# Weights and ada matrix laid out in memory as contiguous 512-KB tiles in the order of use

## The chip, the cores and the metric

One Trainium2 chip, all 8 cores, one launch. Every core runs the same program on its own copy of the inputs in device memory; it computes 128 of the 1024 rows of the output. The metric is the device time of the slowest core, in microseconds, the median of several runs. What `kernel()` does to the inputs on the host before the launch is not timed.

## The reference, cut to what matters

One residual block with 1024 tokens of width 1024, in fp32:

```
mod = c @ w_ada + b_ada                      # 1024 x 6144; six rows: shift, scale, gate, twice
h = modulate(rmsnorm(x, g_mix), sh1, sc1)
proj = h @ w_in                              # 1024 x 3080: q,k,v of 8 stick-breaking heads,
                                             # q,k,v of 8 forgetting heads, 8 forget logits
o_sb, o_fx = stick_breaking(...), forgetting_attention(...)
gates = sigmoid(h @ w_gate + b_gate)         # 1024 x 2048
merged = g_sb * (o_sb @ w_out_sb) + g_fx * (o_fx @ w_out_fox)
x = x + gt1 * (merged @ w_o)
h = modulate(rmsnorm(x, g_mlp), sh2, sc2)
u = square(relu(h @ w_ff1 + b_ff1))          # 1024 x 4096
x = x + gt2 * (u @ w_ff2 + b_ff2)            # 4096 x 1024
return rmsnorm(x, g_final)
```

## The kernel before, in words

Keys and values are computed for all 1024 tokens on every core, all else for the core's own 128 rows. Each matrix product is done with operands split into a high and a low half in fp32r: three matmuls (`three`, L461 to L463) take the place of one.

**Weights come in quarters**: 120 tiles of 128 partitions x 1024 fp32, 512 KB each, in the fixed order of `ORDER`: values, keys k0 to k7 (one quarter for each pair of heads), queries, the gates g0 to g3, the two branch outputs, w_o, and 32 quarters each of w_ff1 and w_ff2. SP alone loads them, in that order, into a ring of 6 slots, later 14 (`slot_of`); `load_quarter` (L340 to L347) waits for the counter `w_used`, which TensorE raises as it finishes a quarter, and issues one DMA (L346). For each quarter ScalarE then writes the high half (`hi_quarters`, L919), VectorE the low half (`lo_quarters`, L1310; POOL three early ones), and TensorE waits for the low half. All three engines take the quarters in order, at places in their programs that are written out by hand between their other work.

What differs is the source pattern of the DMA (`quarter_source`):

- a quarter of keys (8 of them) is 128 columns of w_in at 8 row blocks: 8 pieces of 512 bytes for each partition
- values, queries, gates, w_o, w_ff1 and w_ff2 (104 quarters) are 512 columns at 2 row blocks: 2 pieces of 2 KB. The rows of the matrices are 12,320 bytes (w_in), 8 KB (w_gate), 4 KB (w_o, w_ff2) and 16 KB (w_ff1) apart
- the branch outputs w_out_sb and w_out_fox (8 quarters) are whole rows, 4 KB for each partition

**The ada matrix** comes in 40 tiles of the same size, 4 KB for each partition at rows 24 KB apart. The 8 of the first scale go through SP at the start and through TensorE (`scale1_tile`, L527). The other 32 are issued by POOL (L404, L410, L424) into small rings, each when VectorE has used the tile before it in its slot (`ada_used`); VectorE multiplies each by its entry of c and adds (L1287, L1290), and after eight TensorE sums over partitions (`mod_sums`, L477). The last 24 (`load_late`) are interleaved with the fox values, the fox queries and k4. POOL also loads rows for the end (b_ff2, g_final), ScalarE the bias rows of the gates and of the MLP, both spread over 128 partitions.

x is loaded by SP at the start in eight tiles that are contiguous 512-KB pieces in memory.

**Order around the places that the prediction speaks of.** VectorE: `late_steps(12, 16)`, the low halves of quarters 26 and 27 (third and fourth of the fox queries) and 28 (k4), the shift, `late_steps(16, 20)`, then the low half of k4's product. TensorE: fox values, fox queries, `mod_sums`, `keys(4, 0)`, `keys(4, 1)`, gate 2, scores. In the MLP, for each chunk of 512 hidden columns (4 quarters): VectorE has four low halves, the bias (L1728), the activation (L1730) and the low half of the chunk before (L1716).

Of the kernel before, what the change touches and what calls it, by code (L numbers as in the profile page):

```python
# [37 lines left out]
PAIRS = HEADS // 2  # L38
# [44 lines left out]
def slot_of(i):  # L83
    if i < GROWS:
        return i % SLOTS
    if i < GROWS + MORE:
        return SLOTS + i - GROWS
    return slot_of(i - SLOTS - MORE)


def used_before(i):

    if i < GROWS:
        return i - SLOTS + 1
# [14 lines left out]
def build_block(nc, x, x_own, c, w_ada, b_ada, g_mix, w_in, b_f, w_gate, b_gate, w_out_sb, w_out_fox,
                w_o, g_mlp, w_ff1, b_ff1, w_ff2, b_ff2, g_final, own_pos, key_pos, f_sign, out):  # L110

    tiles_of = lambda w: w.rearrange("l (k p) n -> p (l k) n", p=P)
    ada_t, in_t, gate_t, wo_t, ff1_t = map(tiles_of, (w_ada, w_in, w_gate, w_o, w_ff1))
    osb_t, ofx_t, ff2_t = map(tiles_of, (w_out_sb, w_out_fox, w_ff2))
    rows_of = lambda v: v.rearrange("l (r q) -> (l r) q", q=P)
    spread = lambda v, n0, n: v.rearrange("l d -> (l d)")[n0:n0 + n].partition_broadcast(P)
    fparts_dram = nc.dram_tensor("fparts_dram", [HEADS, 3, T], BF16, kind="Internal").ap()

    def quarter_source(i):

        for name, n in reversed(ORDER):
            if i >= FIRST[name]:
                j = i - FIRST[name]
                break
        if name[0] == "k":
            p = int(name[1])
            col = D_MIX + P * p if p < PAIRS else 4 * D_MIX + P * (p - PAIRS)
            return in_t[:, :, col:col + P]
        if name in ("v_sb", "q_sb", "v_fx", "q_fx"):
            col = {"q_sb": 0, "v_sb": 2, "q_fx": 3, "v_fx": 5}[name] * D_MIX  # L130
            return in_t[:, 2 * j:2 * j + 2, col:col + D_MIX]
        if name[0] == "g":
            col = int(name[1]) * HALF
            return gate_t[:, 2 * j:2 * j + 2, col:col + HALF]
        if name in ("out_sb", "out_fx"):
            return (osb_t if name == "out_sb" else ofx_t)[:, j:j + 1, :]

        w, pairs = {"wo": (wo_t, KT // 2), "ff1": (ff1_t, KT // 2), "ff2": (ff2_t, D_FF // P // 2)}[name]
        return w[:, 2 * (j % pairs):2 * (j % pairs) + 2, HALF * (j // pairs):HALF * (j // pairs) + HALF]
# [19 lines left out]
    w_f_raw = at("w_f_raw", R_V + 9 * KB + KB // 2, [P, KT, HEADS], F32)  # L159
# [17 lines left out]
    w_raw = [at(f"w_raw{s}", o, [P, D], F32) for s, o in enumerate(spots)]  # L177
# [78 lines left out]
    with ExitStack() as ctx:  # L256
# [6 lines left out]
        ada_in = [sem(f"ada_in{k}") for k in range(KT)]  # L263
# [3 lines left out]
        w_loaded = [sem(f"w_loaded{s}") for s in range(SLOTS + MORE)]  # L267
# [67 lines left out]
        @block.sync  # L335
        def _(sp):
            def load_x(t):
                dst, src = (x_in[:, t, :], x[t]) if t < TB else (xo_in[:, :], x_own)
                sp.dma_start(dst, src).then_inc(x_loaded[t], 16)

            def load_quarter(i):

                if used_before(i) > 0:
                    sp.wait_ge(w_used, used_before(i))
                src = quarter_source(i)
                sp.dma_start(w_raw[slot_of(i)][:, :].rearrange("p (k n) -> p k n", k=src.shape[1]), src  # L346
                             ).then_inc(w_loaded[slot_of(i)], 16)  # L347

            for r, v in ((ROW_C, c), (ROW_GMIX, g_mix), (ROW_BADA, b_ada), (ROW_GMLP, g_mlp)):
                src = rows_of(v)  # L350
                sp.dma_start(pack[r:r + src.shape[0], :], src).then_inc(pack_loaded, 16)
            for k in range(KT):
                if k == KT // 2:
                    load_x(0)
                sp.dma_start(ada_first[:, k, :], ada_t[:, k, D * SC1:D * SC1 + D]).then_inc(ada_in[k], 16)
            load_quarter(0)
            load_quarter(1)
            load_x(1)
            load_quarter(2)
            load_quarter(3)  # L360
            for t in X_ORDER[2:]:
                load_x(t)
            for dst, src in ((own_col[:, :], own_pos), (key_row[:, :], spread(key_pos, 0, HALF)),
                             (q_f_raw[:, :], f_sign), (bf_col[:, :], b_f.rearrange("l h -> h l")),
                             (w_f_raw[:, :, :], in_t[:, :, 6 * D_MIX:6 * D_MIX + HEADS])):
                sp.dma_start(dst, src).then_inc(small_loaded, 16)
            for i in range(4, FIRST["ff1"] + SLOTS + MORE):
                load_quarter(i)
            for i in range(FIRST["ff1"] + SLOTS + MORE, QUARTERS):
                load_quarter(i)  # L370

# [6 lines left out]
        def _(pool):  # L378
            g = nc.gpsimd
# [19 lines left out]
            for k in range(KT):  # L399
                if k >= ADA_SLOTS:  # L400
                    pool.wait_ge(ada_used, k - ADA_SLOTS + 1)
                else:
                    pool.wait_ge(x_loaded[3 + k], 16)
                g.dma_start(ada_ring[k % ADA_SLOTS][:, :], ada_t[:, k, D * SH1:D * SH1 + D]  # L404
                            ).then_inc(ada_loaded[k % ADA_SLOTS], 16)

            def load_mid(k):

                pool.wait_ge(ada_used, KT + k - MID_SLOTS + 1 if k >= MID_SLOTS else KT)
                g.dma_start(ada_mid[k % MID_SLOTS][:, :], ada_t[:, k, D * GT1:D * GT1 + D]  # L410
                            ).then_inc(ada_mid_loaded[k % MID_SLOTS], 16)

            def load_late(n):

                if n < LATE_SLOTS:

                    pool.wait_ge(wT_copied, 3 * PAIRS)
                    pool.wait_ge(probs_turned, 3 * PAIRS)
                    if n == LATE_SLOTS - 1:
                        pool.wait_ge(av_done, PAIRS)  # L420
                else:
                    pool.wait_ge(ada_used, 2 * KT + n - LATE_SLOTS + 1)
                col = D * LATE_MODS[n // KT]
# [850 lines left out]
        def _(dve):  # L1274
# [525 lines left out]
```

## Time and profile before

| | |
|---|---|
| runs (3) | 517.52 us median, 517.45 to 518.37 |
| the profiled execution | 520.48 us, with a span of 518.7 us on its slowest core, core 7 |
| spans of the 8 cores | 499.1 to 518.7 us |
| bytes through DMA on core 7 | 98.86 MB, 191 GB/s over the span |
| DMA queues | q1 is SP's, q0 is POOL's, q10 is ScalarE's |

The span is the time from the first to the last instruction of one core in the profiled execution. Busy times of TensorE are of modelled ends. "Busy" on an engine doesn't count the time in which it waits for a semaphore.

In the windows, DMA share is the mean busy share of the core's 16 DMA engines (it can pass 1.00 a little, since it is cut at the edges), and the last number is the rate in GB/s of that core alone.

### The profile page before, as it was taken

Reading aid. Unit: us, or ns where it says so; the run is one execution under the profiler, and the core shown is the slowest. Engines: PE = TensorE matmul, PEld = TensorE weight load, DVE = VectorE, ACT = ScalarE, POOL = GpSimd, SP = SyncE. Lnnn points to the kernel's source line nnn. Section 1 sums busy time; section 2 is a strip of 40 time slices with the busy share of each in tenths; the row PEclk is TensorE's granted clock in tenths of the full one; section 3 lists DMA queues with packets and bytes.
Section 4 is the critical chain, followed back from the end, with each engine's and each line's share of the span. In section 5 each row is a group of like instructions: output and inputs, shape, how many; then the busy total and the mean of one; then the engine's idle time right before and its main releaser. Section 6 shows DMA issues by size and latency. Waiting matters only on the chain.

```text
span 518.7 us, 5921 instructions; the slowest of 8 cores (499.1 to 518.7 us)
## 1 busy us (share of the span) xinstructions
PE 471.3 (91%) x2351; PEld 390.6 (75%) x2351; DVE 334.4 (64%) x414; ACT 245.9 (47%) x339; POOL 34.6 (7%) x61
## 2 busy tenths in 40 slices
PE   4999999998999999999499999996977996979995
PEld 4998888886888877788377778775757775757895
DVE  0024699966766684297348534448469996989994
ACT  0329762856525630610224333347276754666681
POOL 1014011000100002012110000000000000000000
PEclk9999999999999999999869799999989798999998
DMA  6999341659533377328995210149599999999951
GB/s 180 296 314 212 119 138 44 179 137 259 136 83 81 82 182 249 117 77 251 276 335 170 97 40 1 40 117 366 165 294 286 237 261 270 302 317 281 371 222 40
DMA packets 49991, 98.86 MB, mean 191 GB/s; under 512 B 4426, under 2 KB 12696, under 8 KB 49964
## 3 DMA queue, kind: packets, MB, share of 16 engines
q1 hardware_dynamic: 41820, 72.43, 47.0%
q0 software_dynamic: 6272, 22.65, 14.7%
q10 hardware_dynamic: 1872, 3.41, 2.5%
q8 instruction: 18, 0.29, 0.2%
q14 instruction: 9, 0.07, 0.1%
HBM read 97.90 MB, written 0.57 MB: 190 GB/s over the span
## 4 chain that ended last, share of the span: by engine, by line
PE 67%; DMA 13%; DVE 10%; ACT 7%; issue 2%; SPq 0%; DVEq 0%; ACTq 0%
PE ps L461 17%; PE ps L463 16%; PE ps L462 16%; DMA w_raw<-w_ff 6%; PE ps L527 5%; DMA w_raw<-w_in 5%; PE ps L646 4%; DVE w_lo L1310 4%; ACT w_hi L919 2%; PE ps L632 2%; ACT sq_junk L950 1%; PE ps L477 1%; DMA ada_first<-w_ada 1%; DMA w_raw<-w_gate 1%; DVE ada_sum L1290 1%
## 5 line engine op out<-in xcount | busy, mean ns | idle before, releaser
L1310 DVE TENSOR_TENSOR w_lo<-w_raw,w_hi 128x1024 fp32r<-128x1024 f32 x117 | 138.8, 1220 | 35.3 <-ACT w_hi L919 33.6
L919 ACT ACTIVATE w_hi<-w_raw 128x1024 fp32r<-128x1024 f32 x120 | 124.3, 1057 | 68.5 <-DMA w_raw<-w_ff 31.2
L461 PE MATMUL ps<-w_hi,h_hi 128*128 128x512 f32 x192 | 78.6, 409 | 1.7 <-DVE w_lo L1310 1.1
L463 PE MATMUL ps<-w_hi,h_lo 128*128 128x512 f32 x192 | 76.3, 397 | 0.0
L462 PE MATMUL ps<-w_lo,h_hi 128*128 128x512 f32 x192 | 76.1, 396 | 0.0
L461 PE MATMUL ps<-h_hi,w_hi 128*128 128x512 f32 x128 | 53.0, 414 | 1.0 <-DVE w_lo L1310 1.0
L462 PE MATMUL ps<-h_lo,w_hi 128*128 128x512 f32 x128 | 51.8, 405 | 0.0
L463 PE MATMUL ps<-h_hi,w_lo 128*128 128x512 f32 x128 | 51.7, 404 | 0.0
L461 PEld LDWEIGHTS ps<-w_hi,h_hi 128*128 128x128 f32 x192 | 36.9, 192 | 10.4 <-DVE w_lo L1310 2.0
L463 PEld LDWEIGHTS ps<-w_hi,h_lo 128*128 128x128 f32 x192 | 36.8, 192 | 8.2
L462 PEld LDWEIGHTS ps<-w_lo,h_hi 128*128 128x128 f32 x192 | 37.1, 193 | 7.1
L1050 ACT ACTIVATE k_hi<-ps 128x512 fp32r<-128x512 f32 x16 | 9.5, 596 | 57.9 <-PE ps L463 57.9
L1452 DVE TENSOR_TENSOR k_lo<-ps,k_hi 128x512 fp32r<-128x512 f32 x16 | 11.1, 691 | 37.3 <-ACT k_hi L1050 37.3
L1290 DVE SCALAR_TENSOR_TENSOR ada_sum<-ada_late,cols,ada_sum 128x1024 f32<-128x1024 f32 x21 | 27.0, 1284 | 6.4 <-DMA ada_late<-w_ada 4.7
L461 PE MATMUL ps<-w_hi,u_hi 128*128 128x256 f32 (+1 forms) x96 | 30.8, 320 | 0.0
L463 PE MATMUL ps<-w_hi,u_lo 128*128 128x256 f32 (+1 forms) x96 | 30.6, 319 | 0.0
L462 PE MATMUL ps<-w_lo,u_hi 128*128 128x256 f32 (+1 forms) x96 | 30.6, 318 | 0.0
L527 PE MATMUL ps<-cols,ada_first 128*128 128x1 f32 x128 | 27.5, 351 | 3.1 <-DMA ada_first<-w_ada 3.1
L461 PEld LDWEIGHTS ps<-h_hi,w_hi 128*128 128x128 f32 x128 | 25.4, 199 | 6.2 <-DVE w_lo L1310 1.1
L527 PEld LDWEIGHTS ps<-cols,ada_first 128*128 128x128 f32 x128 | 27.5, 333 | 3.2 <-DMA ada_first<-w_ada 3.2
L463 PEld LDWEIGHTS ps<-h_hi,w_lo 128*128 128x128 f32 x128 | 25.3, 198 | 5.6
L462 PEld LDWEIGHTS ps<-h_lo,w_hi 128*128 128x128 f32 x128 | 25.3, 198 | 5.2
(217 smaller groups left out, 775.4 us busy)
## 6 DMA issues: line engine op xcount, KB each, us to landing
w_raw<-w_ff SPq DMA_DIRECT2D x64, 512.0 KB, 12.6
w_raw<-w_in SPq DMA_DIRECT2D x24, 512.0 KB, 8.2
ada_late<-w_ada POOLq DMA_DIRECT2D x24, 512.0 KB, 6.8
w_raw<-w_gate SPq DMA_DIRECT2D x16, 512.0 KB, 7.8
ada_first<-w_ada SPq DMA_DIRECT2D x8, 512.0 KB, 11.4
x_in<-x SPq DMA_DIRECT2D x8, 512.0 KB, 16.9
ada_ring<-w_ada POOLq DMA_DIRECT2D x8, 512.0 KB, 5.4
ada_mid<-w_ada POOLq DMA_DIRECT2D x8, 512.0 KB, 5.4
```

Of the source, the lines that this page charges most:

```text
L461: pe.matmul(dst, a[0], b[0], start=start, stop=False)
L462: pe.matmul(dst, a[0], b[1], start=False, stop=False)
L463: return pe.matmul(dst, a[1], b[0], start=False, stop=stop)
L477: mm = pe.matmul(ps[:, bank, col + k:col + k + 1], sums[:, P * k:P * k + P], ones[:, 0:1], start=True, stop=True)
L527: mm = pe.matmul(ps[:, 1, n:n + 1], ada_first[:, k, P * n:P * n + P], cols[:, ROW_C + k:ROW_C + k + 1], start=False, stop=k == KT - 1, ski ...
L632: mm = pe.transpose(ps[:, bank, P * n:P * n + P], src[:, P * n:P * n + P], ident[:, :])
L646: mm = pe.matmul(ps[:, bank, P * e:P * e + P], v_nat[:, kb, P * (p % PAIRS):P * (p % PAIRS) + P], wT[:, kb if e else TB + kb, :], start=kb ...
L919: A(w_hi[s][:, :], w_raw[s][:, :], ACT.Copy).then_inc(w_hi_made, 1)
L1050: A(k_t[0][:, halves[hf]], ps[:, k_bank(p) + hf, :], ACT.Copy).then_inc(k_hi_made, 1)
L1290: V.scalar_tensor_tensor(out=dst[:, :], in0=tile, scalar=ck, in1=dst[:, :], op0=ALU.mult, op1=ALU.add).then_inc(ada_used, 1)
L1310: V.tensor_tensor(w_lo[s][:, :], w_raw[s][:, :], w_hi[s][:, :].bitcast(F32), ALU.subtract).then_inc(w_lo_dve, 1)
L1452: V.tensor_tensor(k_t[1][:, halves[hf]], ps[:, k_bank(p) + hf, :], k_t[0][:, halves[hf]].bitcast(F32), ALU.subtract).then_inc(k_copied, 1)
```

## The change

`kernel()` builds two new inputs on the host and hands them over in place of the seven weight matrices and of w_ada: `w_quarters`, shape 120 x 128 x 1024, which holds quarter i as one contiguous piece of 512 KB in the layout that its slot has in SBUF, and `ada_tiles`, 6 x 8 x 128 x 1024. The 8 forget columns of w_in go into a small `w_forget`, 128 x 8 x 8. In the kernel the source patterns are replaced; the destinations in SBUF, the waits, the queues and the order of all DMAs stay.

```diff
-    def quarter_source(i):
...
-        if name[0] == "k":
-            p = int(name[1])
-            col = D_MIX + P * p if p < PAIRS else 4 * D_MIX + P * (p - PAIRS)
-            return in_t[:, :, col:col + P]
...
                 if used_before(i) > 0:
                     sp.wait_ge(w_used, used_before(i))
-                src = quarter_source(i)
-                sp.dma_start(w_raw[slot_of(i)][:, :].rearrange("p (k n) -> p k n", k=src.shape[1]), src
-                             ).then_inc(w_loaded[slot_of(i)], 16)
+                sp.dma_start(w_raw[slot_of(i)][:, :], w_quarters[i]).then_inc(w_loaded[slot_of(i)], 16)
...
-                sp.dma_start(ada_first[:, k, :], ada_t[:, k, D * SC1:D * SC1 + D]).then_inc(ada_in[k], 16)
+                sp.dma_start(ada_first[:, k, :], ada_tiles[SC1, k]).then_inc(ada_in[k], 16)
...
-                             (w_f_raw[:, :, :], in_t[:, :, 6 * D_MIX:6 * D_MIX + HEADS])):
+                             (w_f_raw[:, :, :], w_forget)):
...
-                g.dma_start(ada_ring[k % ADA_SLOTS][:, :], ada_t[:, k, D * SH1:D * SH1 + D]
+                g.dma_start(ada_ring[k % ADA_SLOTS][:, :], ada_tiles[SH1, k]
...
-                g.dma_start(ada_mid[k % MID_SLOTS][:, :], ada_t[:, k, D * GT1:D * GT1 + D]
+                g.dma_start(ada_mid[k % MID_SLOTS][:, :], ada_tiles[GT1, k]
...
-                g.dma_start(ada_late[n % LATE_SLOTS][:, :], ada_t[:, n % KT, col:col + D]
+                g.dma_start(ada_late[n % LATE_SLOTS][:, :], ada_tiles[LATE_MODS[n // KT], n % KT]
...
+def weight_quarters(np, w_in, w_gate, w_out_sb, w_out_fox, w_o, w_ff1, w_ff2):
...
+    out = np.empty((QUARTERS, P, D), np.float32)
+    for name, n in ORDER:
+        for j in range(n):
...
+            out[FIRST[name] + j] = src.reshape(P, D)
+    return out
...
+    laid["ada_tiles"] = np.asarray(inputs["w_ada"])[0].reshape(KT, P, 6, D).transpose(2, 0, 1, 3)
+    laid["w_forget"] = np.asarray(inputs["w_in"])[0, :, 6 * D_MIX:].reshape(KT, P, HEADS).transpose(1, 0, 2)
```

The lines left out of `weight_quarters` pick the same columns and row blocks as `quarter_source` did.

## Rows read from the trace of the kernel before

**Rows 1.** The page, core 7: busy time, and the count of DMA packets

```profile
PE 471.3 (91%) x2351; PEld 390.6 (75%) x2351; DVE 334.4 (64%) x414; ACT 245.9 (47%) x339; POOL 34.6 (7%) x61
...
DMA packets 49991, 98.86 MB, mean 191 GB/s; under 512 B 4426, under 2 KB 12696, under 8 KB 49964
```

**Rows 2.** The chain of waits, core 7: start us, us, what

```profile
112.85 5.61 DMA w_raw<-w_gate
...
182.74 7.19 DMA w_raw<-w_in
...
244.36 17.39 DMA w_raw<-w_in
...
421.40 18.76 DMA w_raw<-w_ff
...
447.35 14.84 DMA w_raw<-w_ff
```

**Rows 3.** Windows, core 7: PE, PEld, DVE, ACT, POOL busy, PEclk, DMA share, GB/s

```profile
245.00:265.00 20.00, 12.44 (x46) 9.86 (x45) 8.32 (x9) 4.14 (x5) 2.14 (x4) 0.76 0.99 294
265.00:300.00 35.00, 34.24 (x134) 26.51 (x134) 21.38 (x25) 12.20 (x17) 2.11 (x4) 0.84 0.51 168
```

**Rows 4.** Timeline of TensorE, core 7: start, us, what [idle before]

```profile
252.45 0.79 PE L461 MATMUL ps<-w_hi,h1o_hi 128*128 128x512 f32 x1 [4.04 <-DVE w_lo L1310]
...
257.92 0.50 PE L461 MATMUL ps<-w_hi,h1o_hi 128*128 128x512 f32 x1 [2.54 <-DVE w_lo L1310]
...
264.14 0.80 PE L461 MATMUL ps<-h_hi,w_hi 128*128 128x512 f32 x1 [0.97 <-DVE w_lo L1310]
```

**Rows 5.** DMA queues, core 7, 250 to 258 us: packets, MB, share of 16 engines

```profile
q0 software_dynamic: 469, 1.73, 77.2%
q1 hardware_dynamic: 503, 0.35, 20.3%
```

**Rows 6.** Windows with both cores loading: first two of core 7, then core 6

```profile
24.00:32.00 8.00, 8.00 (x40) 8.00 (x40) 1.23 (x1) 2.11 (x2) 2.35 (x1) 1.00 0.98 317
400.00:480.00 80.00, 67.17 (x290) 52.93 (x289) 70.57 (x82) 50.33 (x60) 1.05 (x2) 0.94 0.96 277
...
24.00:32.00 8.00, 8.00 (x39) 8.00 (x40) 1.23 (x1) 2.12 (x2) 2.35 (x1) 1.00 1.00 322
400.00:480.00 80.00, 76.92 (x393) 63.81 (x392) 76.39 (x78) 55.89 (x60) 0.00 (x0) 1.00 1.00 329
```

**Rows 7.** VectorE's groups by shape, core 7, 400 to 480 us

```profile
L1310 DVE TENSOR_TENSOR w_lo<-w_raw,w_hi 128x1024 fp32r<-128x1024 f32 x43 | 50.4, 1219 | 7.6 <-ACT w_hi L919 7.4
L1730 DVE SCALAR_TENSOR_TENSOR u_nat<-u_nat 128x512 f32<-128x512 f32 x8 | 5.5, 692 | 0.3
```

**Rows 8.** DMA of core 7, 120 to 126 us, quarters k1 to k3 alone

```profile
DMA packets 2900, 1.52 MB, mean 253 GB/s; under 512 B 41, under 2 KB 2864, under 8 KB 2900
```

**Rows 9.** DMA, 354 to 359 us: core 7, and below it core 6

```profile
DMA packets 674, 2.03 MB, mean 407 GB/s; under 512 B 68, under 2 KB 68, under 8 KB 674
...
DMA packets 59, 0.11 MB, mean 22 GB/s; under 512 B 6, under 2 KB 6, under 8 KB 59
```

**Rows 10.** Windows, 480 to 495 us: core 7, and below it core 6

```profile
480.00:495.00 15.00, 15.00 (x91) 13.40 (x90) 13.71 (x13) 10.10 (x10) 0.00 (x0) 1.00 1.03 375
...
480.00:495.00 15.00, 12.63 (x103) 12.15 (x101) 11.52 (x16) 8.05 (x13) 0.00 (x0) 1.00 0.17 59
```

**Rows 11.** The tile w_f_raw, core 7: its first reader

```profile
L1016 ACT ACTIVATE w_f<-w_f_raw x1: 242/242/242, 100.5 to 100.5; 128x64 fp32r<-128x64 f32 x1
```

**Rows 12.** The cores: span and granted clock

```profile
core 3: 515.1 us, clock 0.968
```

**Rows 13.** The page, core 7: DMA queues over the whole span, packets, MB, share

```profile
q1 hardware_dynamic: 41820, 72.43, 47.0%
q0 software_dynamic: 6272, 22.65, 14.7%
```

**Rows 14.** Timeline of POOL, core 7: its issue of a late ada tile

```profile
245.17 0.55 POOL L424 DMA_DIRECT2D ada_late<-w_ada  x1 [2.71 <-DVE ada_sum L1290]
```

More of the change, by code:

```diff
@@ L106, in lo_count, with build_block @@
     return sum(1 for j in range(i + 1) if lo_on_pool(j) == lo_on_pool(i))
[L109 to L114, printed above, removed]
+def build_block(nc, x, x_own, c, ada_tiles, b_ada, g_mix, w_quarters, w_forget, b_f, b_gate, g_mlp, b_ff1, b_ff2,
+                g_final, own_pos, key_pos, f_sign, out):
     rows_of = lambda v: v.rearrange("l (r q) -> (l r) q", q=P)
@@ L117, in build_block @@
     fparts_dram = nc.dram_tensor("fparts_dram", [HEADS, 3, T], BF16, kind="Internal").ap()
-    def quarter_source(i):
[L121 to L124, printed above, removed]
-        if name[0] == "k":
-            p = int(name[1])
-            col = D_MIX + P * p if p < PAIRS else 4 * D_MIX + P * (p - PAIRS)
-            return in_t[:, :, col:col + P]
[L129 to L139, printed above, removed]
     KB = 1024
@@ L422, in load_late @@
                     pool.wait_ge(ada_used, 2 * KT + n - LATE_SLOTS + 1)
-                col = D * LATE_MODS[n // KT]
-                g.dma_start(ada_late[n % LATE_SLOTS][:, :], ada_t[:, n % KT, col:col + D]
+                g.dma_start(ada_late[n % LATE_SLOTS][:, :], ada_tiles[LATE_MODS[n // KT], n % KT]
                             ).then_inc(ada_late_loaded[n % LATE_SLOTS], 16)
@@ L1763, in _ @@
                                    in1=row_gfin[:, halves[1]], op0=ALU.mult, op1=ALU.mult).then_inc(out_made, 1)
-_SHARED = ["c", "w_ada", "b_ada", "g_mix", "w_in", "b_f", "w_gate", "b_gate", "w_out_sb", "w_out_fox",
-           "w_o", "g_mlp", "w_ff1", "b_ff1", "w_ff2", "b_ff2", "g_final"]
+_SHARED = ["c", "ada_tiles", "b_ada", "g_mix", "w_quarters", "w_forget", "b_f", "b_gate", "g_mlp", "b_ff1", "b_ff2",
+           "g_final"]
+def weight_quarters(np, w_in, w_gate, w_out_sb, w_out_fox, w_o, w_ff1, w_ff2):
+    tiles = lambda w: np.asarray(w)[0].reshape(-1, P, w.shape[2]).transpose(1, 0, 2)
+    in_t, gate_t, osb_t, ofx_t, wo_t, ff1_t, ff2_t = map(tiles, (w_in, w_gate, w_out_sb, w_out_fox, w_o, w_ff1, w_ff2))
+    out = np.empty((QUARTERS, P, D), np.float32)
+    for name, n in ORDER:
+        for j in range(n):
+            if name[0] == "k":
+                p = int(name[1])
+                col = D_MIX + P * p if p < PAIRS else 4 * D_MIX + P * (p - PAIRS)
+                src = in_t[:, :, col:col + P]
+            elif name in ("v_sb", "q_sb", "v_fx", "q_fx"):
+                col = {"q_sb": 0, "v_sb": 2, "q_fx": 3, "v_fx": 5}[name] * D_MIX
+                src = in_t[:, 2 * j:2 * j + 2, col:col + D_MIX]
+            elif name[0] == "g":
+                col = int(name[1]) * HALF
+                src = gate_t[:, 2 * j:2 * j + 2, col:col + HALF]
+            elif name in ("out_sb", "out_fx"):
+                src = (osb_t if name == "out_sb" else ofx_t)[:, j:j + 1, :]
+            else:
+                w, pairs = {"wo": (wo_t, KT // 2), "ff1": (ff1_t, KT // 2), "ff2": (ff2_t, D_FF // P // 2)}[name]
+                src = w[:, 2 * (j % pairs):2 * (j % pairs) + 2, HALF * (j // pairs):HALF * (j // pairs) + HALF]
+            out[FIRST[name] + j] = src.reshape(P, D)
+    return out
 def kernel(**inputs):
@@ L1775 @@
     x = np.asarray(inputs["x"]).reshape(2 * CORES, QH, D)
-    shared = {name: np.ascontiguousarray(inputs[name]) for name in _SHARED}
+    laid = dict(inputs)
+    laid["w_quarters"] = weight_quarters(np, *[inputs[n] for n in ("w_in", "w_gate", "w_out_sb", "w_out_fox", "w_o",
+                                                                   "w_ff1", "w_ff2")])
+    laid["ada_tiles"] = np.asarray(inputs["w_ada"])[0].reshape(KT, P, 6, D).transpose(2, 0, 1, 3)
+    laid["w_forget"] = np.asarray(inputs["w_in"])[0, :, 6 * D_MIX:].reshape(KT, P, HEADS).transpose(1, 0, 2)
+    shared = {name: np.ascontiguousarray(laid[name]) for name in _SHARED}
     shared["x"] = x.reshape(TB, P, D)
```

## The prediction

> **What bounds the kernel now.** I read the totals first [rows 1]: on the slowest core TensorE is busy 91% of the span, VectorE 64%. Second, the chain of waits [rows 2]: next to matmuls it holds five transfers of weights, 5.61, 7.19, 17.39, 18.76 and 14.84 us from issue to landing, 63.8 us together. Each is a transit, not a stall: other work lay beside most of it. What the stalls cost is read in the windows. Two places matter.
>
> **Place A, 245 to 265 us.** TensorE is busy 12.44 of 20 us, so it idles 7.56 us, and its granted clock is 0.76 there and 0.84 in the 35 us behind, part of the time at 1.2 instead of 2.4 GHz [rows 3]. The idle splits into 4.04 us before the third tile of the fox queries, 2.54 us before the fourth and 0.97 us before the tile of keys k4 [rows 4], each behind VectorE's low half of that tile, which follows ScalarE's high half and the landing by some 2.4 us. k4 was issued at 244.36 us and took 17.39 us [rows 2]. Between 250 and 258 us SP's queue q1 moved 503 packets with 0.35 MB and POOL's q0, the ada tiles, 469 packets with 1.73 MB [rows 5]: packet for packet the queues had about equal turns, but SP's, mostly 512-byte rows of k4, carried 0.7 KB each and POOL's 3.7 KB.
>
> **Place B, 400 to 480 us**, the first MLP product and the start of the second. Core 7 loads 277 GB/s at a DMA share of 0.96 and TensorE idles 12.8 us; core 6, with the same program, gets 329 GB/s and idles 3.1 us [rows 6]. VectorE is the next limit: four quarters cost it 4 x 1.22 for the low halves and about 0.69 each for bias, activation and the hidden low half, 6.95 us for 2.10 MB, which is 302 GB/s [rows 7]. So a faster supply stops paying there soon.
>
> **The change part by part.**
>
> *Tiles of keys* (eight): 1024 packets of 512 bytes become 128 of 4 KB. Alone on the engines such tiles ran at 253 GB/s [rows 8], against 407 GB/s for a stretch that begins with whole 4-KB rows of w_out_fox and goes over to w_o [rows 9]: 0.524 MB takes 2.07 us, then 1.29 us. That alone is 0.8 us a tile. The larger effect is the turns: with 4-KB packets on both queues SP would get half of the 261 GB/s of that window instead of a sixth, 1.04 MB in 8 us where it got 0.35 MB [rows 5]. I expect k4 to land near 255 us instead of 261.8, and the fourth query tile, now 2-KB packets against 4-KB ones, 3 us earlier. The third tile moves least, as POOL's earlier tiles stand ahead of it: I leave 2.6 us of its 4.04 us idle. So A gives 7.56 - 2.6 = **5 us**; bounds 7.6 us (all the idle) and a loss of 1 us (POOL's tiles now late, see the rivals).
>
> *Clock.* The fall comes after the idle of A: if the shorter idle spares core 7 the 0.84 of 265 to 300 us [rows 3], 34.24 x 0.16 = 5.5 us come back; if not, nothing. I take **2 us**, nearer to nothing, since the 2.6 us of idle stay in front of it.
>
> *Two-kilobyte tiles* (104 of 120 quarters): 256 packets become 128, at whole-tile contiguity. With core 6 nearly idle (59 GB/s) core 7 loaded 2-KB rows of w_ff at 375 GB/s [rows 10], against the 407 GB/s above, when core 6 moved 22 GB/s [rows 9]: 9% more. With both cores loading, 24 to 32 us is mostly x, already contiguous 512-KB tiles: 317 + 322 = 639 GB/s; 400 to 480 us is w_ff: 277 + 329 = 606 GB/s [rows 6]. That is 5% more. Between 5 and 9 I take 7: the 80 us of B at 7% more are 80 - 80/1.07 = **5 us**. Bounds: nothing, and 12.83 - 3.08 = 9.75 us (core 6's pace). VectorE's cover fits: it is busy 70.6 of 80 us on core 7 and 76.4 on core 6, so 5.8 us until it is as full as there.
>
> The HBM Reference of the Trainium skill (Specifications (TRN2)) puts a core at about 358 GB/s with both cores of a pair streaming. By it B would run at VectorE's pace and give its full bound; the trace does not agree, with 277 and 329 GB/s in B and 317 and 322 early on.
>
> *Other transfers on the chain*: a g0 quarter and a v_fx quarter, 5.61 + 7.19 = 12.8 us of transit [rows 2]. At 7% that is 0.9 us; part of each is start and completion, so **0.5 us**; bounds 0 and 2 us. The ada tiles had 4-KB rows before, only their pitch changes (24 KB to 4 KB): nothing, bound within the same 2 us. The forget column's 1024 packets of 32 bytes become 128 of 256; it is issued near 31 us and first read at 100.5 us [rows 11], so nothing, under the x stage and the first value products. The eight w_out quarters were whole 4-KB rows already: nothing. No instruction is added, moved or removed on any engine, and no wait; SP issues the same 120 DMAs in the same order. What is laid out is laid out before the launch.
>
> **Sum.** 5 + 2 + 5 + 0.5 = 12.5 us. The profiled execution took 520.48 us, 1.8 more than its span of 518.7, and 3.0 more than the median 517.52; the sum takes it to 508.0, and the median to 505.0. Core 3 (515.1) [rows 12] is the next slowest; the same program gives it the same two places, so it should come down too. The bounds add to 24.9 us less (7.6 + 5.5 + 9.8 + 2) and 1 us more.
>
> **Rivals.**
>
> *Only the keys gain* (0.24). B stays as it is, because what is short there is what both cores draw on, whatever the packets. For it: over the whole run q0, nearly all 4-KB packets, takes 14.7% for 22.65 MB and q1, mostly 2 KB, 47.0% for 72.43 MB, 0.65% per MB both [rows 13]. Against: the 639 beside the 606. Time: 517.5 - 5 - 1 - 0.5 = 511.
>
> *Supply ceases to bind* (0.18). Every core runs B at core 6's pace or better, VectorE at 302 GB/s, and place A loses its idle: 517.5 - 7 - 2 - 9 - 1 = 498.5. For it: the 1.10 between 407 and 375, and core 6. Against: core 6 gets 329 partly because core 7 gets 277.
>
> *Nothing moves* (0.06). The Trainium skill's page DMA: Bandwidth & Descriptors (Specifications) names 512 bytes as the least transfer for line rate; by it even k4 was at full rate. In this kernel that would mean that the landing of k4 is set by the bytes queued ahead of it, and B by bytes alone: 517.5. The rows speak against it, 253 to 407 GB/s [rows 8, 9].
>
> *Slower: the contiguous tile crowds the memory* (0.07). All 16 engines then read within one 512-KB piece, where they now spread over 2 MB of w_ff1, and the rate with both cores loading falls. Place: B, which is 80 us at 277 GB/s; each 1% less costs 0.8 us. It decides from 10% (the 7.5 us of A and the clock gone); at 17% it ends at 517.5 - 7.5 + 13.5 = 523.5. Against: x has this very layout and moves 317 GB/s beside 322.
>
> A smaller counter-effect stands inside the forecast: with equal turns the ada tiles 16 to 19, of which the first is issued at 245.17 us [rows 14], get 130 GB/s, 4 us each. VectorE needs them right behind k4's low half; if they came after 262 us they would hold the low halves of k4's product, up to 4 us, and A would shrink to 1.
>
> **How the numbers follow.** Forecast 0.45, only the keys 0.24, supply 0.18, nothing 0.06, slower 0.07. Faster by over 0.2% (1 us, about what a measurement of this kernel can tell from none) are the first three, 0.87; same 0.06; slower 0.07. The range of 498 to 514 leaves out the last two and the far end of the supply case.
>
> **What would show it.** Packets fall from 49,991 to about 28,600 (8 x 896, 104 x 128 and 896 fewer), those under 2 KB from 12,696 to some 3,600 [rows 1]. k4 lands within 13 us of its issue; TensorE idles under 4 us in A; the clock line there is 9s. In B each core moves 290 GB/s or more and idles under 9 us. If packets are fewer and B's rate is unchanged, the keys rival holds; if B's rate is above 320 on both cores, the supply one; if it is below 250, the slower one. If POOL's ada tiles stand on the chain near 260 us, A was given back.

## The result, and the profile after

The changed kernel takes 0.9742 of the time of before, with a 95% interval of 0.9697 to 0.9788. With the median of before, 517.65 us, that is 504.3 us. Two of its four executions fell in the chip's slower state, in which a part of the cores runs at a lower clock, and are left out here as such executions are in every ratio below; the other two took 504.04 and 506.87 us. The first is the profiled one, with a span of 502.2 us. A repeat with five executions (a1_changed) gave 0.9713, 0.9679 to 0.9747 (median 501.59 us). 505.0 us was forecast, 508.0 for the profiled execution.

The page after, of core 6, now the slowest:

```profile
PE 465.4 (93%) x2343; PEld 387.2 (77%) x2351; DVE 333.5 (66%) x414; ACT 246.1 (49%) x339; POOL 34.4 (7%) x61
...
PEclk9999999999999999999999899998899799899998
...
DMA packets 28615, 98.86 MB, mean 197 GB/s; under 512 B 3530, under 2 KB 3608, under 8 KB 28588
...
q1 hardware_dynamic: 20444, 72.43, 45.7%
q0 software_dynamic: 6272, 22.65, 14.7%
```

The bytes are those of [rows 1], the packets 21,376 fewer, all of them SP's: q0 still has 6272 [rows 13]. Busy times are near those of before, so what fell is idle time and time at the low clock.

The cores after, with span and granted clock:

```profile
core 2: 495.0 us, clock 0.982
...
core 6: 502.2 us, clock 0.972
core 7: 499.1 us, clock 0.978
```

The spans went from 499.1 to 518.7 us to 495.0 to 502.2: the mean fell by 12.6 us (511.2 to 498.6), the slowest core by 16.5. Core 7, the slowest before, gained 19.6. Part of that is the lot of one execution: over 23 executions of the kernel before, cores 6 and 7 averaged 508.5 and 513.0 us, where the profiled one had 499.1 and 518.7, and the mean over the cores was 510.7. The repeat of the change averaged 495.7 and 498.1 us on these two cores and 496.9 over all.

**Place A.** The windows of core 7 after (columns as in [rows 3]), with place B as the third:

```profile
245.00:265.00 20.00, 17.02 (x72) 13.85 (x72) 10.44 (x11) 7.97 (x11) 3.17 (x6) 0.83 0.98 325
265.00:300.00 35.00, 34.24 (x148) 25.84 (x147) 20.30 (x25) 11.49 (x18) 0.00 (x0) 0.90 0.43 140
400.00:480.00 80.00, 75.64 (x383) 62.31 (x382) 79.65 (x81) 59.44 (x63) 0.00 (x0) 1.00 0.99 334
```

TensorE idles 2.98 us in A instead of 7.56 [rows 3]. Of the three waits of [rows 4] one is left, in the timeline of TensorE after (start, us, what, idle before it):

```profile
249.11 0.79 PE L432 MATMUL ps<-w_hi,h1o_hi 128*128 128x512 f32 x1 [2.98 <-DVE w_lo L1281]
```

The DMA queues of core 7 after, 244 to 252 us, the answer to [rows 5] (packets, MB, share of 16 engines):

```profile
q1 hardware_dynamic: 453, 1.66, 69.7%
q0 software_dynamic: 228, 0.82, 31.4%
```

SP moved 1.66 MB in 8 us where it had moved 0.35, in fewer packets (453 for 503). Tile k4 was issued at 242.1 us and landed 10.6 us later instead of 17.4; over the eight cores 8.2 to 11.3 us instead of 13.4 to 17.4.

**Place B.** Core 6 after:

```profile
245.00:265.00 20.00, 16.62 (x77) 13.13 (x76) 11.49 (x13) 8.99 (x11) 2.64 (x5) 0.91 0.99 320
...
400.00:480.00 80.00, 72.81 (x355) 60.27 (x354) 73.96 (x76) 53.94 (x57) 0.00 (x0) 0.98 1.00 309
```

The pair loads 309 + 334 = 643 GB/s instead of 606 [rows 6], 6% more. On core 7 VectorE is busy 79.65 of the 80 us: there it has no room left. Little is left on TensorE either. It idles 4.36 us on core 7, always before work that waits for VectorE's activation, and 3.0 us or more on every core of every kernel with a ratio. The pair's lots have changed over, too: core 6, which had 329 GB/s before, now has 309. The chain of waits of core 6 (start us, us, what) still holds four transfers, the last in B; that of core 7 holds none in the MLP any more:

```profile
2.23 4.35 DMA ada_first<-ada_tiles
...
111.42 5.45 DMA w_raw<-w_quarters
...
240.28 8.78 DMA w_raw<-w_quarters
...
408.34 18.09 DMA w_raw<-w_quarters
```

On core 0 POOL's ada tiles, off the chain of core 7 before, are what is late in front of A (the same view):

```profile
228.98 7.05 DMA ada_late<-ada_tiles
237.63 8.07 DMA ada_late<-ada_tiles
```

**Where the time went.** I split each span at the moments at which `w_used` counts a quarter as done. "A" is from the end of quarter 24, the first of the fox queries, to that of quarter 28, k4, some 30 us long before; "B" is from quarter 59 to quarter 87, the rest of w_ff1. Times in us:

| | to 24 | A: to 28 | to 33 | to 59 | B: to 87 | to the end | span |
|---|---|---|---|---|---|---|---|
| before, mean of 8 cores | 245.4 | 28.9 | 25.4 | 107.2 | 50.4 | 54.0 | 511.2 |
| after, mean of 8 cores | 244.1 | 22.2 | 25.6 | 107.2 | 46.3 | 53.1 | 498.6 |
| before, core 7 | 247.1 | 31.1 | 26.4 | 108.1 | 51.5 | 54.5 | 518.7 |
| after, core 7 | 244.8 | 23.4 | 26.3 | 105.6 | 46.0 | 53.0 | 499.1 |

Of 12.6 us, A gives 6.7, B 4.1, the start 1.3, the end 0.9. In A the fall is idle time and clock together. In the window 245 to 270 us, mean of 8 cores, TensorE was busy 17.74 us at a clock of 0.79 and is now busy 21.77 at 0.94. Busy time times clock goes from 14.0 to 20.4 us of full-clock work, some 3.5 of the 6.4 from 4.03 us less idle and 3.0 from the clock (roughly, as the clock is that of the window and not of its busy time alone).

### The profile page after: what moved, and what is told of

Its sections match the earlier page's. It is cut to its first block, busy times and chain, and to the rows that moved or that the text cites. A ratio compares the mean times of both kernels' runs of the same rounds, so it can differ in the third digit from the quotient of the medians.

```text
span 502.2 us, 5913 instructions; the slowest of 8 cores (495.0 to 502.2 us)
## 1 busy us (share of the span) xinstructions
PE 465.4 (93%) x2343; PEld 387.2 (77%) x2351; DVE 333.5 (66%) x414; ACT 246.1 (49%) x339; POOL 34.4 (7%) x61
## 2 busy tenths in 40 slices
DMA packets 28615, 98.86 MB, mean 197 GB/s; under 512 B 3530, under 2 KB 3608, under 8 KB 28588
## 3 DMA queue, kind: packets, MB, share of 16 engines
q0 software_dynamic: 6272, 22.65, 14.7%
q10 hardware_dynamic: 1872, 3.41, 3.4%
## 4 chain that ended last, share of the span: by engine, by line
PE 75%; DVE 11%; DMA 7%; ACT 4%; issue 1%; SPq 0%; DVEq 0%; ACTq 0%
PE ps L432 19%; PE ps L434 18%; PE ps L433 18%; DVE w_lo L1281 7%; DMA w_raw<-w_quarters 6%; PE ps L498 5%; PE ps L617 5%; ACT w_hi L890 2%; PE ps L462 2%; PE ps L448 2%; PE ps L603 2%; DVE ada_sum L1261 1%; PE ps L492 1%; DMA ada_first<-ada_tiles 1%; PE ps L670 1%
## 5 line engine op out<-in xcount | busy, mean ns | idle before, releaser
L1281 DVE TENSOR_TENSOR w_lo<-w_raw,w_hi 128x1024 fp32r<-128x1024 f32 x117 | 138.1, 1220 | 24.2 <-ACT w_hi L890 23.8
L890 ACT ACTIVATE w_hi<-w_raw 128x1024 fp32r<-128x1024 f32 x120 | 124.1, 1057 | 51.5 <-DMA w_raw<-w_quarters 51.2
L432 PE MATMUL ps<-h_hi,w_hi 128*128 128x512 f32 x128 | 51.4, 402 | 0.0
L434 PE MATMUL ps<-h_hi,w_lo 128*128 128x512 f32 x128 | 50.6, 396 | 0.0
L433 PE MATMUL ps<-h_lo,w_hi 128*128 128x512 f32 x128 | 50.4, 394 | 0.0
```

Source lines behind the costliest of these rows:

```text
L432: pe.matmul(dst, a[0], b[0], start=start, stop=False)
L433: pe.matmul(dst, a[0], b[1], start=False, stop=False)
L434: return pe.matmul(dst, a[1], b[0], start=False, stop=stop)
L890: A(w_hi[s][:, :], w_raw[s][:, :], ACT.Copy).then_inc(w_hi_made, 1)
L1281: V.tensor_tensor(w_lo[s][:, :], w_raw[s][:, :], w_hi[s][:, :].bitcast(F32), ALU.subtract).then_inc(w_lo_dve, 1)
```

## The experiments

The theory after this result: what held SP's tiles up was the size of their packets beside POOL's 4-KB ones (A) and on their own (B), and the clock is a consequence of the idle. Its rivals: that contiguity counts (one 512-KB piece, not far rows); that the keys do it all; that the clock of the second stretch goes its own way.

The table gathers what follows. A and B are means of 8 cores, GB/s the mean over the cores from 400 to 480 us.

| kernel | ratio | interval | mean span | A | B | GB/s in B |
|---|---|---|---|---|---|---|
| before | 1 | | 511.2 | 28.9 | 50.4 | 297 |
| changed | 0.9742 | 0.9697–0.9788 | 498.6 | 22.2 | 46.3 | 322 |
| a1_changed | 0.9713 | 0.9679–0.9747 | 496.1 | 21.5 | 46.2 | 324 |
| a2_k4_only | 0.998 | 0.9956–1.0005 | 506.3 | 23.6 | 48.1 | 304 |
| a3_keys_only | 0.9975 | 0.9947–1.0003 | 506.4 | 24.8 | 48.9 | 305 |
| a4_all_but_keys | 0.9822 | 0.9785–0.9858 | 502.8 | 27.7 | 45.8 | 323 |
| c1_old_pieces | 0.9924 | 0.9892–0.9957 | 507.2 | 30.5 | 46.9 | 309 |
| c2_far_rows | 0.973 | 0.9695–0.9766 | 497.4 | 22.3 | 46.5 | 321 |
| c3_warm | 0.9673 | 0.9639–0.9707 | 495.8 | 21.1 | 45.3 | 325 |
| c4_warm_sums_later | 0.9635 | 0.9599–0.967 | 493.0 | 21.1 | 45.3 | 316 |

### One part of the change alone

**a1_changed** is the changed kernel again, beside the next three.

> The changed kernel once more, to have its ratio and its profile beside those of the parts. Both theories, packet size and contiguity: 0.974 of the kernel before, 0.970 to 0.979, and from quarter 24 used to quarter 28 used (k4) about 22 us on the mean of the cores, against 28.9 before.

It came out at 0.9713, with A at 21.5 us.

**a2_k4_only** is the kernel before with one quarter, k4, taken from a contiguous tile, and **a3_keys_only** the same with all eight keys; **a4_all_but_keys** is the changed kernel with the keys read from w_in as before.

```diff
-                src = quarter_source(i)
+                src = w_quarters[LAID.index(i)].unsqueeze(1) if i in LAID else quarter_source(i)
...
+LAID = [FIRST[n] + j for n, m in ORDER for j in range(m) if n == "k4"]       # a2
+LAID = [FIRST[n] + j for n, m in ORDER for j in range(m) if n[0] == "k"]     # a3
```

> One tile of 120, k4, as 4-KB rows in a contiguous piece, all else as before. Theory of turns (each queue's packets alternate, so k4's 512-byte rows lose against POOL's 4-KB ones): k4 lands 5 us or more earlier after its issue (17.4 us before, on core 7), the span from quarter 24 to 28 falls by 3 to 5 us, place B is unchanged, the kernel takes 0.991 to 0.995. Theory that bytes queued ahead set the landing: k4 saves its own 0.8 us at most and the kernel takes 0.998 to 1.000.

> All eight tiles of keys as contiguous 4-KB rows, the 104 quarters of 2-KB rows and the ada matrix as before. Theory of turns: as with k4 alone, within 1 us of it, since k5 to k7 land with room to spare: 0.990 to 0.995. If every shorter transfer counts, 8 x 0.8 us more: 0.982 to 0.985.

> The changed kernel with the eight tiles of keys read from w_in in pieces of 512 bytes, as before. My theory: B keeps its gain of 4 us and A keeps part, that of the fox queries, so 0.982 to 0.987; k4 again takes more than 14 us to land. If the keys are nothing: 0.974 as with the whole change. If they are all: 0.995 or more.

k4 alone takes the mean A from 28.9 to 23.6 us; the other seven keys add nothing (24.8). But the time hardly moves, 0.998 and 0.9975. Both lie outside what the theory of turns was given, 0.991 to 0.995 and 0.990 to 0.995, and a2 in the range of its rival, although k4 landed as the theory has it (on core 7 after 11.5 us instead of 17.4, on the even cores after 8.7 to 9.3). So the turns were right and their worth was not.

The gain of 4.9 us in the mean span of the profiled execution is too large a reading. Over all executions in the ratios, the mean over the cores and the slowest core take, in us:

| | executions | mean of cores | slowest core |
|---|---|---|---|
| before | 23 | 510.7 | 515.2 |
| a2_k4_only | 12 | 508.2 | 513.9 |
| a3_keys_only | 10 | 507.7 | 513.8 |
| a4_all_but_keys | 5 | 502.7 | 506.0 |
| a1_changed | 5 | 496.9 | 500.4 |

One place where A's gain is lost is the stretch behind it, from quarter 28 to 33, which takes 27.3 us in the mean of a2 and took 25.4 before. TensorE comes to the last sum over the ada tiles earlier and waits for VectorE's part of it, 1.0 to 2.9 us on six of the eight cores where it was 0.75 to 0.78 on all. On core 0 of a2:

```profile
277.50 2.24 PE L477 MATMUL ps<-ones,ada_sum 128*128 128x1 f32 x16 [2.94 <-DVE ada_sum L1290]
```

The other is the clock, on some cores. Core 3 of a2 shows it, beside core 1. TensorE's timeline of core 3, then of core 1:

```profile
251.06 0.50 PE L461 MATMUL ps<-w_hi,h1o_hi 128*128 128x512 f32 x1 [3.36 <-DVE w_lo L1310]
257.07 0.79 PE L461 MATMUL ps<-w_hi,h1o_hi 128*128 128x512 f32 x1 [3.41 <-DVE w_lo L1310]
...
251.45 0.79 PE L461 MATMUL ps<-w_hi,h1o_hi 128*128 128x512 f32 x1 [3.24 <-DVE w_lo L1310]
255.81 0.50 PE L461 MATMUL ps<-w_hi,h1o_hi 128*128 128x512 f32 x1 [1.44 <-DVE w_lo L1310]
```

and the window 255 to 270 us of the same two, core 3 first (columns as in [rows 3]):

```profile
255.00:270.00 15.00, 12.93 (x41) 10.93 (x42) 7.14 (x7) 3.47 (x4) 2.12 (x4) 0.55 1.00 314
...
255.00:270.00 15.00, 14.19 (x72) 12.07 (x73) 11.01 (x12) 6.28 (x8) 2.11 (x4) 1.00 1.02 348
```

Core 3 waits 3.41 us for the fourth fox query and then runs at a clock of 0.55, nearly all of it at 1.2 GHz. Core 1 waits 1.44 us and runs at 2.4. Their A is 31.0 and 23.8 us: 1.97 us more idle at this wait goes with 7.2 us. With the keys large, the fox queries in their 2-KB packets are what is late next, and on some cores they are late enough for the clock to fall: on core 3 of a2, and on cores 3, 5 and 7 of a3, where A takes 28.4 to 30.7 us. This isn't all that makes a core slow: cores 1, 4, 5 and 7 of a2 pass A in 21.1 to 23.9 us and still end at 507.7 to 511.1, where cores 0, 2 and 6 end near 499. Core 7 lost its time ahead of A (quarter 24 ends at 251.8 us), the others mostly from B on, which a2 leaves as it was.

a4 shows the other half. B is that of the changed kernel (45.8), but k4 takes 13.4 to 14.9 us, and TensorE of core 3 waits for it:

```profile
260.12 0.79 PE L440 MATMUL ps<-h_hi,w_hi 128*128 128x512 f32 x1 [5.05 <-DVE w_lo L1289]
```

A stays at 27.7 us, little under the 28.9 of before; the ratio, 0.9822, is at the edge of the range expected. So A needs both parts, the keys and the fox queries. By the table the keys alone give 3.0 us on the mean of the cores and all but the keys 8.0, 11.0 together, where the whole gives 13.8; on the slowest core it is 1.4 and 9.2 against 14.8. As ratios they are 0.25%, with an interval that reaches past nothing, and 1.8% alone, 2.6 to 2.9% together.

### Packet size or contiguity

Four kernels, b1 to b4, have no ratio. In their profiled executions most cores had a granted clock of 0.88 to 0.94 over the whole span, so only A, B and the rates are read of them. **b1_old_pieces** and **b2_far_rows** separate size from place. In the first, each quarter is one contiguous 512-KB piece, but is read in the pieces of before, 512 bytes and 2 KB, laid one behind the other. In the second the packets are 4 KB as in the change, but eight quarters lie interleaved, so that the rows of one are 32 KB apart.

```diff
 # old pieces
-                sp.dma_start(w_raw[slot_of(i)][:, :], w_quarters[i]).then_inc(w_loaded[slot_of(i)], 16)
+                n = pieces_of(i)
+                sp.dma_start(w_raw[slot_of(i)][:, :].rearrange("p (k n) -> p k n", k=n),
+                             w_quarters[i].rearrange("a b -> (a b)").rearrange("(k p n) -> p k n", k=n, p=P)
+                             ).then_inc(w_loaded[slot_of(i)], 16)
 # far rows
-                sp.dma_start(w_raw[slot_of(i)][:, :], w_quarters[i]).then_inc(w_loaded[slot_of(i)], 16)
+                sp.dma_start(w_raw[slot_of(i)][:, :], w_quarters[i // 8, :, i % 8, :]).then_inc(w_loaded[slot_of(i)], 16)
```

(`pieces_of` gives 8 for keys, 1 for the branch outputs, 2 for the rest. The host lays the quarters out to match.)

> Every quarter is one contiguous 512-KB piece, in the order of use, but inside it the pieces of a partition stand apart, so that packets keep their old sizes (512 bytes for keys, 2 KB for 104 quarters, 4 KB for 8). Theory of packet size: nothing of A is gained and little of B, 0.995 to 1.000, k4 takes 15 us or more to land. Theory of contiguity: all of the gain, 0.974.

> The mirror of it: 4-KB packets as in the changed kernel, but the rows of a quarter stand 32 KB apart (eight quarters share a 4-MB piece). Theory of packet size: all of the gain, 0.972 to 0.978. Theory of contiguity: A or B gives back its part, 0.985 or more; a half-way result, 0.978 to 0.985, would put B's share on contiguity.

The profiles gave A 31.0 us and 22.1, and B 47.5 and 46.1. The same two kernels ran again and have a ratio:

> Contiguous 512-KB pieces with packets of the old sizes, again, for a whole time. From its first look: quarters 24 to 28 took 31.0 us on the mean of the cores, the kernel before 28.9. Theory of packet size: A as before, k4 lands 15 us or more after its issue, the kernel takes 0.990 to 1.000. Theory of contiguity: 0.974 or less.

> 4-KB packets with the rows of a quarter 32 KB apart, again, for a whole time. Theory of packet size: 0.968 to 0.976, the same as the changed kernel. Theory of contiguity: 0.985 or more.

Far rows of 4 KB give all of the gain, 0.973. Contiguous tiles in small pieces give 0.9924, and nothing in A: 30.5 us, k4 15.3 to 19.0 us in transit. The timeline of TensorE on core 7 of c1 has all three waits back:

```profile
250.15 0.50 PE L440 MATMUL ps<-w_hi,h1o_hi 128*128 128x512 f32 x1 [3.21 <-DVE w_lo L1289]
...
253.76 0.80 PE L440 MATMUL ps<-w_hi,h1o_hi 128*128 128x512 f32 x1 [1.16 <-DVE w_lo L1289]
...
264.32 0.79 PE L440 MATMUL ps<-h_hi,w_hi 128*128 128x512 f32 x1 [4.42 <-DVE w_lo L1289]
```

They come to 8.79 us. On core 7 of c2 there are three shorter ones, 2.76 us together:

```profile
247.92 0.50 PE L432 MATMUL ps<-w_hi,h1o_hi 128*128 128x512 f32 x1 [1.93 <-DVE w_lo L1281]
...
250.10 0.49 PE L432 MATMUL ps<-w_hi,h1o_hi 128*128 128x512 f32 x1 [0.53 <-DVE w_lo L1281]
...
253.73 0.50 PE L432 MATMUL ps<-h_hi,w_hi 128*128 128x512 f32 x1 [0.30 <-DVE w_lo L1281]
```

The queues of core 7 of c1, 250 to 258 us:

```profile
q0 software_dynamic: 434, 1.57, 54.9%
q1 hardware_dynamic: 892, 1.01, 41.6%
```

SP has twice POOL's packets here and still fewer bytes.

For A this decides: it is the packets. For B it doesn't. Contiguous pieces of 2 KB (c1) take 46.9 us there at 309 GB/s, far rows of 4 KB (c2) 46.5 us at 321, and the old tiles 48.1 to 50.4 us at 297 to 305 (before, a2, a3). By the rate c1 stands nearer to the old tiles, by the time nearer to c2. So contiguity alone may give 2.2 us of B against the mean of the old tiles, 49.1, and how much of B's gain belongs to the size of the packets isn't shown.

**b3_mlp_only** lays only the 64 quarters of w_ff1 and w_ff2 as tiles (`LAID` of those two names, in the kernel before).

> Only the 64 quarters of w_ff1 and w_ff2 as contiguous 4-KB rows. My theory: A as before, B (quarter 59 used to 87 used, 50.4 us on the mean of the cores) falls to 46 to 47, the kernel takes 0.988 to 0.993. If B's rate is what two cores can draw, whatever the packets: 0.998 to 1.001.

A stayed at 28.6 us, as before; B was 47.3 us, 46.7 to 48.3 on every core, against 50.4 before, at the low clock named above. Three profiles with B's tiles in the old form gave 50.4, 48.1 and 48.9 us (before, a2, a3), the change and its repeat 46.3 and 46.2. So B is worth 2.9 us against their mean of 49.1 and 4.2 against the largest.

### VectorE as the bound of B

**b4_low_on_pool** gives POOL one low half in four from quarter 68 to quarter 92, seven in all, in the changed kernel, since VectorE was busy 79.65 of 80 us on core 7.

```diff
-LO_ON_POOL = (1, 2, 3)
+LO_EARLY = (1, 2, 3)
+LO_MLP = tuple(FIRST["ff1"] + AHEAD + 2 + 4 * n for n in range(7))
+LO_ON_POOL = LO_EARLY + LO_MLP
...
+            for i in LO_MLP:
+                lo_quarter(i)
```

> The changed kernel with one low half in four of the MLP's quarters, seven in all, moved from VectorE to POOL, which idles there. Tests whether VectorE is now what bounds B. If so: a chunk costs VectorE 5.7 us in place of 6.95 and the kernel takes 1 to 5 us less than the changed one (0.965 to 0.973 of before). If POOL's two-input subtraction of 2.4 us holds VectorE up for its own length: equal or slower, 0.974 to 0.985.

B became 52.5 us, against 46.1 of b2 at a clock as low. VectorE's groups on core 0, 400 to 470 us, in b4 (columns as in [rows 7]):

```profile
L1285 DVE TENSOR_TENSOR w_lo<-w_raw,w_hi 128x1024 fp32r<-128x1024 f32 x36 | 46.0, 1336 | 0.0
L1705 DVE SCALAR_TENSOR_TENSOR u_nat<-u_nat 128x512 f32<-128x512 f32 x8 | 12.9, 1614 | 0.3
```

and in the changed kernel:

```profile
L1281 DVE TENSOR_TENSOR w_lo<-w_raw,w_hi 128x1024 fp32r<-128x1024 f32 x45 | 52.5, 1220 | 2.5 <-ACT w_hi L890 2.4
L1701 DVE SCALAR_TENSOR_TENSOR u_nat<-u_nat 128x512 f32<-128x512 f32 x8 | 5.5, 692 | 0.3
```

The activation, which reads SBUF twice, takes 1614 ns in the mean instead of 692, and the low halves 1336 instead of 1220: 7.4 + 4.2 us more beside POOL's subtractions, of about 2.65 us each. The low halves read SBUF twice as well; the bias and the hidden low half, with one input in PSUM, keep their 0.68 us. The Trainium skill's page SBUF — State Buffer (SBUF: two separate sides) says that a VectorE operation with two SBUF inputs and a GpSimd operation that reads SBUF exclude each other for a whole instruction; these rows agree. Seven operations given away save 7 x 1.22 = 8.5 us of VectorE and cost it 11.6. That is 3 of the 6.4 us by which B grew; where the rest comes from isn't shown. As POOL got in VectorE's way, the run doesn't tell whether VectorE alone bounds B in the changed kernel.

### The clock

**c3_warm** keeps TensorE busy in the two waits for the fox queries, with 10 and 2 matmuls of 128x128 whose result nobody reads. **c4_warm_sums_later** also moves the last ada sum behind the first half of the next keys, as a wait of 0.75 to 0.78 us stood before it on every core of the changed kernel.

```diff
-            own_dense("q_fx", Q_BANKS[1])
-
...
+            own_dense("q_fx", Q_BANKS[1], 0, 4)
+            keep_warm(1, 10)
+            own_dense("q_fx", Q_BANKS[1], 4, 6)
+            keep_warm(1, 2)
+            own_dense("q_fx", Q_BANKS[1], 6, KT)
...
             scores(PAIRS)
-            pe.wait_ge(ada_used, 5 * KT)
-            mod_sums(MOD_BANKS[3], 0, ada_sum[3]).then_inc(mod_summed, 1)
             for p in range(PAIRS, 2 * PAIRS - 1):
                 keys(p + 1, 0)
+                if p == PAIRS:
+                    pe.wait_ge(ada_used, 5 * KT)
+                    mod_sums(MOD_BANKS[3], 0, ada_sum[3]).then_inc(mod_summed, 1)
                 keys(p + 1, 1)
```

(The first hunk is in both, the second in c4 alone. In the first, TensorE's two waits for the forget values, left out here, now stand ahead of the queries.)

> The changed kernel with 12 more matmuls of 128 x 128 on the identity into an idle PSUM bank, in the two waits of the fox queries. My theory of A: part of what the late tiles cost is that TensorE falls to 1.2 GHz behind its idle. If so no window from 245 to 270 us grants under 0.95, quarters 24 to 28 take 18 to 20 us in place of 22, and the kernel 0.962 to 0.968 of before. If the landings alone set A: 22 us and 0.971 or a little more.

> c3 with the last sum over the ada tiles moved behind the first half of k5's product, which covers TensorE's wait for VectorE's last ada tile (0.76 us before it in the changed kernel, on cores 3 and 7, and the clock at half behind it on core 7). Expected 0.5 to 2 us less than c3 where the clock falls, the same where it doesn't.

The windows of core 0 in c3:

```profile
245.00:270.00 25.00, 24.29 (x125) 20.27 (x124) 17.54 (x18) 10.58 (x14) 2.11 (x4) 1.00 0.98 326
270.00:300.00 30.00, 29.26 (x135) 22.36 (x134) 13.75 (x21) 11.06 (x18) 0.00 (x0) 0.89 0.27 75
```

and in c4 the second of them:

```profile
270.00:300.00 30.00, 30.00 (x154) 23.14 (x153) 16.37 (x25) 10.94 (x18) 0.00 (x0) 1.00 0.26 84
```

In c3 the mean clock from 245 to 270 us is 0.99 (changed kernel 0.94 and, in the repeat, 0.96), and A takes 21.1 us instead of 22.2 and 21.5. From 270 to 300 us it stays below 1, 0.92 in the mean. In c4 it is 1.00 there on all cores, TensorE is busy all 30 us, and the stretch from 28 to 33 falls from 25.4 to 22.3 us. So the two dips are separate: filling the waits of A leaves the second as it was, and the second goes when the last sum is moved. That the wait before the sum is what brings it on is argued only: c4 moves the sum itself as well, and behind the same wait of 0.76 us core 7 of the changed kernel fell to half the clock from 280 to 286 us while core 3 kept all of it.

c3's ratio lies in the range expected, but its mechanism was worth less than expected: A took 21.1 us and not 18 to 20, and over the executions in the ratios the mean of the cores is 496.8 us, as in the repeat of the change (496.9). Their intervals overlap. c4 is the fastest kernel of the study, 499.31 us, 0.9635: 3.65% below before, where the repeat of the change is 2.87% below it, with intervals that just stay apart, and 493.6 us in the mean of the cores.

## Why the prediction was right, and where its steps missed

**The total.** 505.0 against 504.3 (501.6 in the repeat): right in size, by a sum whose terms partly make up for each other. That is in part luck: the clock's 2 us came back in another place than was said, and 2.2 us came from the start and the end, where 0.5 was taken. The profiled execution was forecast at 508.0 and took 504.04, but the one before it, 520.48 us, was a long one of its kind (23 others took 515.13 to 520.08 us).

**Place A, 5 us, and the clock, 2 us.** A gave 6.7 us in the mean, 7.7 on core 7. The idle was judged rightly: it fell by 4.58 us on core 7, one wait of 2.98 us is left where I left 2.6, the third query tile being the one that moves least, and k4 landed at 252.7 us where I expected 255. *Clock* named the wrong place: its term was the 0.84 behind A, "if the shorter idle spares core 7 the 0.84 of 265 to 300 us", and there the clock went to 0.90 with the stretch from 28 to 33 unchanged (25.4, then 25.6 us in the mean). What came back lies inside A, 0.79 to 0.94, some 3 us. The later dip goes when the last ada sum is moved, as c4 shows, and the change doesn't touch that sum.

**Other transfers, 0.5 us.** The g0 quarter on the chain of core 7 went from 5.61 to 5.55 us; the v_fx quarter is no longer on it. With 0.9 us at the end, this term is as small as it was taken.

**What was to be counted.** 28,615 packets (28,600 forecast), 3608 under 2 KB (3600), k4 within 13 us of its issue, under 4 us of idle in A on core 7 (4.27 us on core 4): these came. The clock line has 9s in A on core 6, but core 7 had 0.83 there. No ada tile stands on the chain near 260 us; on core 0 two do before 246 us, so POOL's tiles did become what is late next, without giving A back.

**The turns.** The mechanism held in A: 4-KB packets for SP took k4 from 17.4 to 10.6 us, and c1 and c2 show that it is the packets. The Trainium skill's page DMA: Bandwidth & Descriptors (Queues, rings and completion order) says that an engine takes turns between queues packet by packet; 503 beside 469 packets [rows 5] agrees with equal turns. "Half" of the rate was too simple: after the change SP had 453 packets beside 228, in c1 892 beside 434. Why two to one and no longer one to one isn't settled; the number of tiles that each queue has waiting is one candidate, and wasn't tried.

**The keys as the part that matters in A.** Here the step failed that gave the rival "only the keys gain" 5 + 1 us. Keys alone are worth 0.25% on the slowest core, 1.3 us with an interval that reaches to nothing, and not 6.5. The rival kept A's 5 us whole, although the third and fourth query tiles keep their 2-KB packets in it, and didn't ask what a late one costs. If the fourth stays late, the clock can fall behind it: core 3 of a2 takes 7.2 us longer over A than core 1. And what A gains is in part lost behind it, 1.9 us in the mean of a2, as the ada sums are not ready. The prediction had a counter-effect of the ada tiles at k4's product; this one stands later, at the last sum. With the whole change 28 to 33 grew by 0.2 us only.

**Place B, 5 us.** Mis-sized by a little: 2.9 to 4.2 us in the mean, 5.5 on core 7. The mean rate rose by 7% against the three profiles with old tiles (322 over 302 GB/s), which is the 7% that I took, but I took it for core 7, which rose from 277 to 334 GB/s while core 6 fell from 329 to 309; the time fell by 6 to 8%. The 7% was put on whole 4-KB rows; c1 leaves open how much of it is contiguity. Every core passed 290 GB/s and idles at most 7.2 us. VectorE is full on core 7 at 334 GB/s, more than the 302 that I gave as its pace; that pace was of the chunks of the first product, and the window has some of the second in it. So the rival in which supply ceases to bind comes near on core 7 and not on core 6, whose chain keeps an 18-us transfer. The HBM Reference of the Trainium skill (Specifications (TRN2)) has about 358 GB/s for each of two streaming cores; this pair reaches 309 and 334 with VectorE as a second limit on one of them, so that no run here tests that figure.

**The ada tiles: nothing.** Wrong by up to 1.3 us, within the bound of 2. Of the kernels with a ratio, all with ada tiles reach the end of quarter 24 at 243.9 to 244.2 us in the mean, all with w_ada at 245.4 to 245.6. The first ada transfer on the chain took 6.12 us in the mean of the four odd cores before and 4.80 after, on the even ones 4.2 both times. By the end of quarter 0 the odd cores are 1.3 us ahead and the even 0.1, by the end of quarter 24 it is 2.2 and 0.4; where that second part comes from isn't shown. The packets are the same 4 KB; what differs is that rows 24 KB apart became contiguous. (The forget column goes with them in all these kernels; it is first read at 100 us.)

**The rival that nothing moves** rested on 512 bytes as enough for line rate (the Trainium skill, DMA: Bandwidth & Descriptors, Specifications). The kernels disagree: with 512-byte packets k4 takes 15.3 to 19.0 us (c1), with 4-KB packets 8.5 to 10.2 (c2). **The slower case** did not come: one tile as one 512-KB piece does as well as rows 32 KB apart.

**The slowest core.** I expected core 3 to come down too, and it did, by 17.7 us. That core 6 was slowest in the profiled execution is the lot of that one: in all five of the repeat, and in the other of the change, an odd core was.

## What to carry to other kernels

Where two queues load at once, look at their packets and bytes in the window before the late tile: if one queue sends short packets beside the long ones of the other, it gets few bytes for its turns, and whole 4-KB rows, contiguous or not, mend that. A stall of a few microseconds before TensorE costs its length and can cost the clock behind it, so price both, core by core; a part of a change that leaves the next stall standing may show almost nothing: here k4 alone took 5.3 us out of A in one profile, but 2.5 us off the mean of the cores and 1.3 off the slowest over twelve executions. So don't price a part by one profile. Before work is moved off a full VectorE to POOL, look at which of VectorE's operations read SBUF twice.

## What the runs showed of the hardware

- Two waits of 3.36 and 3.41 us, with 2.6 us of matmuls between them, came with a granted clock of 0.55 from 255 to 270 us, the second wait included; 3.24 and 1.44 us with 1.00 (a2).
- Twelve matmuls of 128x128 that compute nothing raised the clock of a 25-us stretch from 0.94 to 0.99 in the mean, and with the sum moved as well the 30 us behind it came to 1.00, from 0.92 in the changed kernel and 0.95 in its repeat.
- The same 4-KB packets went faster from contiguous tiles than from rows 24 KB apart at the start (4.8 to 5.3 us on odd cores in seven profiles, 5.9 to 6.1 in four; 3.5 to 4.2 and 4.1 to 4.2 on even ones), but not measurably so for weights at 32 KB (0.973 beside 0.9713 and 0.9742). Why the start is different stays open.
- Beside POOL's subtractions VectorE's activation, which reads SBUF twice, took 2.3 times as long in the mean, 1614 for 692 ns, and the low halves, which do too, 1336 for 1220. Operations with one input in PSUM kept their 679 to 685 ns.
